# Three transformer blocks on one core: the modulation matrices read in column groups, a third of them later, the mLSTM between two gate projections, the first two norms turned before they are modulated

### What is the reference?

```python
# block 1
mod = silu(c) @ w_ada + b_ada                       # 1024 x 6144
sh1, sc1, gt1, sh2, sc2, gt2 = split(mod, 6)
h = rmsnorm(x, g_norm1) * (1 + sc1) + sh1
z = h @ w_in                                        # ten parts of 512 columns, and 8 gate columns
u = silu(layernorm(dwconv31(glu_a * sigmoid(glu_b)))); y_a = u @ w_conv_out
q, k = silu(dwconv4(q, k)); y_b = norm(mlstm(q, k, v, i, f)) * sigmoid(o) @ w_m_out
x = x + gt1 * ((sigmoid(g_a) * y_a + sigmoid(g_b) * y_b) @ w_out)
h = rmsnorm(x, g_norm2) * (1 + sc2) + sh2
x = rmsnorm(x + gt2 * moe(h), g_final)              # 32 experts, top 2 of the best group
# blocks 2 and 3: differential attention, then grouped attention; mod from ada_w_2[l] and ada_b_2[l]
for l, attention in enumerate((diff_attention, axial_gqa)):
    x = x + gt1 * attention(rmsnorm(x, norm1_g[l]) * (1 + sc1) + sh1)
    x = x + gt2 * swiglu(rmsnorm(x, norm2_g[l]) * (1 + sc2) + sh2)
```

### What was edited?

The modulation items become two chunks of 128 rows by 2048 columns, 8 KB runs. One such item feeds the four row groups of the output with four column groups, so four items give 2048 finished columns, at rows 0, 32, 64 and 96; the copy, the sum with ones and the bias matmul go, and DVE adds a loaded bias. These rows are transposed by TensorE straight to columns. Of the 36 items 24 stay in the first stage; eight come behind the second block's `a_qkv` (four of them behind the attention), four behind the third block's `b_qkv`. The norms 0 and 1 are scaled by the root in token-major form, transposed, and scaled and shifted by feature while they are copied out, on ACT and DVE; the experts' gathered rows are scaled and shifted at their copy. `w_in` items 8 and 9 stand between the heads of the mLSTM; the gates' small projection stands behind the first `w_in` item.

```diff
-    pairs = [1, 1, 2, 2, 2, 2, 2, 2, 1, 1]
+    after = [2, 3, 2, 3, 2, 3, 2, 3, 0, 0]
...
+            def ada_source(n):
+                l, c0, k0 = n // 12, n // 4 % 3 * 2048, 2 * (n % 4)
+                w = a["w_ada"][0] if l == 0 else a["ada_w_2"][l - 1]
+                return kxn(w)[:, k0:k0 + 2, c0:c0 + 2048]
...
             ada(0)
-            sp.dma_start(x[:, :, :], ...); ada(1)
-            sp.dma_start(mod[:, 0:FIRST, :], ... broadcast ...); sp.dma_start(gvec[:, :], ... broadcast ...)
-            ada(2)
+            for t in range(TT):
+                sp.dma_start(x[:, t, :], a["x"][0, t * P:(t + 1) * P, :]).then_inc(x_in, 16)
+            for n in range(1, 4):
+                ada(n)
+            w_in(0)
...
+            for n in range(24, 32):
+                ada(n)
             for j in range(2):
                 g = plan["a_o"] + j
...
+            def partial(n, o=None):
+                ...
+                for k in range(2):
+                    c = 2 * (n % 4) + k
+                    for q in range(4):
+                        last = pe.matmul(o[32 * q:32 * q + 32, :], csb[:, v + c, :], s[:, k, q * 512:(q + 1) * 512],
+                                         start=(c == 0), stop=(c == KC - 1))
-            def combine(m):
-                ...
+            def turn_rows(g):
+                pe.wait_ge(row_done, g + 1)
+                fill([(rows_at(g)[0:97, c * P:(c + 1) * P], c * P) for c in range(4)])
...
-            for hd in range(NH):
-                scores(hd)
-                if hd >= 1:
-                    numerator(hd - 1)
-            numerator(NH - 1)
+            scores(0)
+            scores(1)
+            w_in(8, 0, g)
+            channel_sum("lnvar", usq_ready, 1, cacc)
+            numerator(0)
+            scores(2)
+            w_in(8, 1, g)
+            numerator(1)
+            scores(3)
+            w_in(9, 0, g)
+            numerator(2)
+            w_in(9, 1, g)
+            numerator(3)
+            turn_rows(5)
...
             project_split("a_qkv", ...)
+            for n in range(24, 28):
+                partial(n, sc[0])
...
+            for n in range(28, 32):
+                partial(n, sc[0])
             pe.wait_ge(o_ready, 1)
             out_turn()
...
             project_split("b_qkv", ...)
+            read(pe, "bkv", 1)
+            for n in range(32, 36):
+                partial(n, acc[2])
...
+            def add_rows(g):
+                o = rows_at(g)[0:97, :]
+                dve.tensor_tensor(o, b[0:97, :], o, ALU.add).then_inc(row_done, 1)
...
+            def modulate(q):      # on DVE; ACT takes chunks 0, 1, 4 and 5
+                if q < 2:
+                    for c in (2, 3, 6, 7):
+                        dve.tensor_scalar(hT[:, c, :], turn_bank(q, c), gs[:, q, c:c + 1], shift_of(q)[:, c:c + 1],
+                                          ALU.mult, ALU.add).then_inc(ht_dve, 1)
```

More of the change, by code:

```diff
@@ L55, in stream_plan @@
 def stream_plan():
-    pairs = [1, 1, 2, 2, 2, 2, 2, 2, 1, 1]
-    assert FIRST + sum(pairs) == 18
-    plan = {f"ada{m}": 2 * m for m in range(FIRST)}
-    m, g = FIRST, 2 * FIRST
+    after = [2, 3, 2, 3, 2, 3, 2, 3, 0, 0]
+    assert 4 + sum(after) == 24
+    plan = {"ada0": 0}
+    plan.update({f"ada_item{n}": n for n in range(4)})
+    n, g = 4, 4
     for j in range(10):
@@ L64, in stream_plan @@
         g += 1
[L65 to L70, removed]
+        for _ in range(after[j]):
+            plan[f"ada_item{n}"] = g
+            n += 1
+            g += 1
+    for name, k in (("conv_out", 1), ("m_out", 1), ("w_out", 2), ("moe", 3 * NBLK), ("a_qkv", 6), ("ada6", 4), ("ada7", 4),
+                    ("a_o", 2), ("ffn0", 2 * FJ), ("b_qkv", 3), ("ada8", 4), ("b_o", 2), ("ffn1", 2 * FJ)):
         plan[name] = g
-        g += n
+        if name[0:3] == "ada":
+            plan.update({f"ada_item{4 * int(name[3]) + i}": g + i for i in range(4)})
+        g += k
     plan["end"] = g
-    return plan, pairs
+    return plan, after
 def gemm_plan():
@@ L81, in gemm_plan @@
     out += [(n, j, "act") for n in ("q", "k", "v", "o") for j in range(2)]
[L82 to L88, removed]
+    out += [("ga", j, "act") for j in range(4)]
+    out += [("lnsum", 0, "dve"), ("negg", 0, "dve"), ("negg", 1, "dve"), ("gb", 0, "act"), ("lnvar", 0, "act"),
+            ("num", 0, "dve"), ("negg", 2, "dve"), ("gb", 1, "act"), ("num", 1, "dve"), ("negg", 3, "dve"), ("gb", 2, "act"),
+            ("num", 2, "dve"), ("gb", 3, "act"), ("num", 3, "dve")]
     out += [(n, j, "dve") for n in ("ya", "yb", "wo") for j in range(4)]
@@ new lines, in ada, with w_in @@
+            def ada(n):
+                g = plan[f"ada_item{n}"]
+                load(slot(g, 2, 2048), ada_source(n), g)
+            def w_in(j):
+                g = plan[f"w_in{j}"]
+                c0 = j * 512 if j < 6 else j * 512 + 8
+                load(slot(g, KC, 512), kxn(a["w_in"][0])[:, :, c0:c0 + 512], g)
+            ada(0)
+            for t in range(TT):
+                sp.dma_start(x[:, t, :], a["x"][0, t * P:(t + 1) * P, :]).then_inc(x_in, 16)
+            for n in range(1, 4):
+                ada(n)
@@ L502, in _ @@
             sp.dma_start(wif, kxn(a["w_in"][0])[:, :, 6 * DC:6 * DC + 8]).then_inc(small_in, 16)
-            sp.dma_start(biases[0:6, :], a["b_ada"].rearrange("l (v d) -> (l v) d", d=D)).then_inc(bias_in, 16)
-            sp.dma_start(biases[6:18, :], a["ada_b_2"].rearrange("l (v d) -> (l v) d", d=D)).then_inc(bias_in, 16)
-            n = 2 * FIRST
+            n = 4
             for j in range(10):
[L507 to L510, removed]
+                if j:
+                    w_in(j)
+                for _ in range(pairs_after[j]):
                     ada(n)
@@ L625, in _, with load_bias @@
                                pattern=[[-1, P]], channel_multiplier=1).then_inc(ident_ready, 1)
[L627 to L632, removed]
-            settle()
+            step(pool.memset(part[:, :, :], 0.0))
+            step(pool.memset(eps6, RMS_EPS))
+            settle()
+            def load_bias(g):
+                l = g // 3
+                b = a["b_ada"][0, g % 3 * 2048:(g % 3 + 1) * 2048] if l == 0 else a["ada_b_2"][l - 1, g % 3 * 2048:(g % 3 + 1) * 2048]
+                if g >= 2:
+                    wait_stored(pool, g - 2)
+                if g >= 7:
+                    wait_stored(pool, g - 1)
+                if g >= 2:
+                    pool.wait_ge(tp_free, turned_rows[g - 1 if g >= 7 else g - 2])
+                pool.dma_start(rows_at(g)[0:97:32, :], b.rearrange("(q n) -> q n", q=4)).then_inc(bias_in[g % 2], 16)
+            load_bias(0)
+            load_bias(1)
             step(pool.memset(ones[:, :], 1.0))
@@ L693, in root @@
                 pool.tensor_tensor(n_out, tmp_, half[:, 0:1].to_broadcast([P, n]), ALU.pow).then_inc(done, 1)
[L695 to L703, removed]
-                    load_mod(0, 2)
[L705 to L716, removed]
-                    pool.dma_start(vrows[r0:r0 + 16, :], mod_dram[l, 3 * z:3 * z + 2, :].rearrange("v (c p) -> (v c) p", p=P))\
-                        .then_inc(vrows_in, 16)
+            for t in range(TT):
+                pool.wait_ge(sq_done, t + 1)
+                root(rstd[:, 0, t:t + 1], stat[:, 0, t:t + 1], stat2[:, 0, t:t + 1], D, RMS_EPS, rstd_done)
+            for g in range(6):
+                store_rows(g)
+                if g + 2 < 6:
+                    load_bias(g + 2)
+                if g == 1:
+                    load_mod(0, 2)
+                    load_gain(2)
+                if g == 2:
+                    for z, src in enumerate((mod_dram[0, 3, :], mod_dram[0, 4, :], a["g_norm2"][0, :])):
+                        if z == 0:
+                            wait_stored(pool, 1)
+                            wait_stored(pool, 2)
+                        pool.dma_start(pcol[:, z, :], src.rearrange("(p k) -> p k", k=KC)).then_inc(pcol_in, 16)
             pool.wait_ge(hm_var, 1)
@@ L723, in _ @@
             pool.wait_ge(merged, 1)
-            for v in range(3, 6):
-                load_mod(0, v)
-            norm_root(1)
+            load_mod(0, 5)
+            wait_x(pool, 1)
+            for t in range(TT):
+                pool.wait_ge(sq_done, squares_before[1] + 2 + t + 1)
+                step(pool.tensor_tensor(stat[:, 1, t:t + 1], st4[:, 0, t, 0:1], st4[:, 0, t, 1:2], ALU.add))
+                settle()
+                root(rstd[:, 1, t:t + 1], stat[:, 1, t:t + 1], stat2[:, 1, t:t + 1], D, RMS_EPS, rstd_done)
             step(pool.iota(iota, pattern=[[1, 2 * S]], base=0, channel_multiplier=0,
@@ L890, in norm_turn @@
-            def norm_turn(k):
-                for t in range(TT):
-                    pe.wait_ge(h_done, 2 * k + t + 1)
-                    for u in range(2):
-                        fill([(h[:, t, (4 * u + c) * P:(4 * u + c + 1) * P], c * P) for c in range(4)])
-                turned()
+                owed[0] += 1
```

(191 more changed lines are left out.)

407 lines of the change are left out of this document (179 added, 228 removed).

### What did one profiled run look like?

How to read it: one execution, slowest core, us unless ns; L and a number is a source line. 1 busy time by engine, 2 the same in 40 slices (tenths; PEclk the granted TensorE clock), 3 DMA queues, 4 the chain that set the end, 5 groups by cost and what they waited for, 6 DMA issues and landing times.

```text
span 1589.8 us, 19730 instructions
## 1 busy us (share of the span) xinstructions
PE 1389.1 (87%) x8076; PEld 929.1 (58%) x8076; DVE 648.6 (41%) x1075; ACT 382.3 (24%) x560; POOL 161.0 (10%) x213
## 2 busy tenths in 40 slices
PE   3899999878599989889889779769999995899997
PEld 1564233333565444444444368558999874799997
DVE  1327564342511111111111264666555557655555
ACT  1101100211110000000000153644333443543333
POOL 1000000100131312312212010000000010000000
PEclk8999999989699999999999989889999997999999
DMA  9889999913369999999999955103645751044630
GB/s 330 305 309 389 386 387 387 356 53 145 97 261 427 425 426 426 427 427 424 427 427 423 406 214 186 53 27 116 216 158 185 253 163 53 27 159 160 205 138 26
DMA packets 139003, 413.81 MB, mean 260 GB/s; under 512 B 5778, under 2 KB 51011, under 8 KB 122434
## 3 DMA queue, kind: packets, MB, share of 16 engines
q1 hardware_dynamic: 135906, 405.50, 66.3%
q0 software_dynamic: 2752, 6.46, 1.3%
q10 hardware_dynamic: 288, 1.05, 0.2%
HBM read 411.87 MB, written 1.11 MB: 260 GB/s over the span
## 4 chain that ended last, share of the span: by engine, by line
PE 57%; DMA 26%; DVE 8%; ACT 3%; SPq 3%; issue 2%; POOL 0%; POOLq 0%; DVEq 0%; ACTq 0%
DMA ring<-in_w_e_up 20%; PE bank L1344 14%; PE bank L926 8%; PE bank L1385 7%; PE bank L1149 6%; PE bank L971 6%; DMA ring<-in_w_in 5%; PE bank L962 4%; PE bank L861 2%; PE bank L1161 2%; SPq L469 2%; PE bank L1183 1%; PE bank L1135 1%; PE bank L818 1%; ACT hT L1657 1%
## 5 line engine op out<-in xcount | busy, mean ns | idle before, releaser
L1149 PE MATMUL bank<-ring,hT 128*64 128x256 f32 x2048 | 231.6, 382 | 24.8 <-DMA ring<-in_w_e_up 14.2
L1149 PEld LDWEIGHTS bank<-ring,hT 128*64 128x64 f32 x2048 | 145.0, 137 | 101.6 <-DMA ring<-in_w_e_up 23.7
L2381 DVE TENSOR_TENSOR ring_low<-ring,w_high_part 128x2048 fp32r<-128x2048 f32 x66 | 150.9, 2292 | 77.8 <-ACT w_high_part L1717 76.6
L1344 PE MATMUL bank<-h_high,w_high_part 128*128 128x256 f32 x640 | 179.5, 281 | 1.6 <-DVE ring_low L2381 1.6
L1344 PE MATMUL bank<-h_low,w_high_part 128*128 128x256 f32 x640 | 179.8, 281 | 0.0
L1344 PE MATMUL bank<-h_high,ring_low 128*128 128x256 f32 x640 | 179.7, 281 | 0.0
L1717 ACT CAST w_high_part<-ring 128x2048 fp32r<-128x2048 f32 x64 | 121.2, 1899 | 60.8 <-PE bank L1385 60.8
L1183 PE MATMUL bank<-ring,phase 128*64 128x512 f32 x512 | 118.3, 604 | 19.8 <-DMA ring<-in_w_e_down 16.6
L1344 PEld LDWEIGHTS bank<-h_high,w_high_part 128*128 128x128 f32 x640 | 120.9, 189 | 2.8 <-DVE ring_low L2381 2.0
L1344 PEld LDWEIGHTS bank<-h_low,w_high_part 128*128 128x128 f32 x640 | 120.2, 188 | 0.7
L1344 PEld LDWEIGHTS bank<-h_high,ring_low 128*128 128x128 f32 x640 | 120.3, 188 | 0.0
(11 more groups left out here) (391 smaller groups left out, 1910.3 us busy)
## 6 DMA issues: line engine op xcount, KB each, us to landing
ring<-in_w_e_gate SPq DMA_DIRECT2D x32, 2048.0 KB, 24.2
ring<-in_w_e_up SPq DMA_DIRECT2D x32, 2048.0 KB, 23.4
ring<-in_w_e_down SPq DMA_DIRECT2D x32, 2048.0 KB, 23.2
ring<-in_ada_w SPq DMA_DIRECT2D x24, 2048.0 KB, 19.2
ring<-in_f_w_in SPq DMA_DIRECT2D x44, 1024.0 KB, 6.5
ring<-in_w_ada SPq DMA_DIRECT2D x12, 2048.0 KB, 14.6
ring<-in_f_w_out SPq DMA_DIRECT2D x22, 1024.0 KB, 5.4
ring<-in_w_in SPq DMA_DIRECT2D x10, 2048.0 KB, 19.8
```

Source lines behind the costliest of these rows:

```text
L1149: last = pe.matmul(sc[0][64 * n:64 * n + 64, m * 256:(m + 1) * 256], xw[:, b % 2, k, :], s[:, k, n * 256:(n + 1) * 256], start=(k == 0), s ...
L1344: last = pe.matmul(sc[m][:, u * S:(u + 1) * S], w[z][:, k, u, :], (hhi, hlo)[y][:, k, :], start=(k == 0 and z == y), stop=(k == KC - 1 and ...
L2381: dve.tensor_tensor(unit(kind, g, ring_low), unit(kind, g), hi.bitcast(F32), ALU.subtract).then_inc(w_low, 1)
```

### How fast was the old version?

| what | value |
|---|---|
| time, median of 3 (lowest, highest) | 1601.77 us (1597.45, 1602.28) |
| the profiled execution: its own time, its span | 1591.85 us, 1589.8 us |
| mean granted TensorE clock | 0.962 |
| PE, PEld, DVE busy | 1389.1, 929.1, 648.6 us |
| ACT, POOL busy | 382.3, 161.0 us |
| read from memory | 411.87 MB, 260 GB/s over the span |

### What was predicted before the run?

The prediction took the first stage as bound by its loads, with TensorE close behind and becoming the bound after the change. 1601.8 us, less 91 gained, plus 10 given back, gave 1520 us, range 1502 to 1540.

### Did it help?

New time over old: 0.967, so faster.

The changed kernel takes 1546.2 us (median of four runs, 1542.2 to 1549.0) against 1599.6 us for the kernel before in the same comparison: 53 us less, ratio 0.967 (95% interval 0.9629 to 0.971).

The account below looks back on a forecast made before the run.

Parts of the forecast that it names:

- the stage becomes bound by TensorE: First stage: one w_in item and 2.5 others need about 18.5 us of TensorE, against 17 to 19 us of loads.
- where 239 had been put: End of the first stage: output projections start near 239 us instead of 328.7, a gain of 90 us.
- the first `w_in` product came 4 us sooner than forecast: Start of the first stage: first w_in product at about 39 us instead of 59.0, with broadcasts, four-step modulation and gates gone from ahead.
- the work up to the norm's sum: First stage: w_in items 0 to 7 cost 112 us, 20 modulation items 36, gates and turned rows 12; TensorE through at about 199.
- 65 us of loads go: First stage: taking twelve of 46 items out removes 25 MB, or 65 us of loads.
- the mLSTM with two `w_in` items inside takes 40 us: mLSTM and norm took 30 us, mostly idle; with 28 us of w_in 8 and 9 inside, both together take 40.
- 10 us are given back behind the stage: Blocks 2 and 3: the twelve moved items, partly hidden, and held-back a_o loads cost 10 us together.
- The other terms together: First stage and second norm: 90 us gained and 1 to 2 us more, entered as 91 us off the kernel time.
- the loads of `a_o`: Attention: six slots hold back the a_o loads, on which the casts wait; counted within the 10 us given back.
- idle time in the attention hides half or more: Blocks 2 and 3: attention leaves TensorE idle, so half or more of the twelve items' 21.4 us is hidden.

### Why was the prediction wrong, and where it was right?

**What made the kernel faster.** The first stage was bound by its loads, and twelve of its 36 modulation items, 25 MB, left it, while the others are loaded in longer runs. In the profiled executions the first output projection, `conv_out`, starts 86.4 us earlier. With twelve items put back into the first stage (the late ones left in place, and the change otherwise whole) it started 41.9 us later, and the kernel took 1587.8 us instead of 1546.2. With the loads also put back to runs of 2 KB it started 59.6 us later, and the kernel took 1602.2 us, the time of the kernel before. So 59.6 of the 86.4 us are items and runs together. The other 27 us, with a first `w_in` product at 35.1 us instead of 59.0, were not tried one by one.

**That the stage becomes bound by TensorE, at about 18.5 us for a `w_in` item and 2.5 modulation items: right.** The trace after has 13.8 us for the first and 1.8 us for each of the others, TensorE busy 96 of 96 us, and no load on the chain. The output projections started at 242.4 us where 239 had been put. That nearness is in part luck: the first `w_in` product came 4 us sooner than forecast (35.1 and not 39), the work up to the norm's sum took 164 us and not 160, and the mLSTM 43.5 and not 40.

**That 65 us of loads go: near the measure with the old runs, loose as an account of the gain.** Taking the twelve items out is worth 58.0 us at the start of `conv_out` when all runs are 2 KB, and 41.9 us when they are long. Long runs are worth 17.7 us with 36 items and 1.6 us with 24. Both relieve the same bound, so each is worth less when the other is there, and the items alone are nearly enough.

**That the mLSTM with two `w_in` items inside takes 40 us: 43.5 us, near, but not for the reason given.** The prediction took 30 us of mostly idle mLSTM and laid 28 us of products into it. With the two items put ahead of the mLSTM the kernel took 1549.8 us in its one execution, and `conv_out` started only 3.9 us later, since the newly ordered mLSTM takes 20.7 us by itself. So its idle time hid only about 4 us of them.

**That 10 us are given back behind the stage: this is the step that failed.** It was 39 us in the two profiled executions (87.0 us ahead at the first expert product, 47.7 at the end), and some 34 by the medians, if the first stage takes the same in each execution, since the profiled one of before was 8 us faster than its median. The other terms together were off by 4 us (87.0 us ahead at the first expert product where 91 had been put). The prediction named one place rightly, the loads of `a_o`, and sized it wrong; the other it did not have:

- The wait for `a_o`, the second block's output projection, on whose first half a cast ahead of the attention waits: 17 us, where it had been lumped with all else into 10. The ring has six slots, and eight modulation items stand in it between `a_qkv` and `a_o`. The slot of `a_o` came free 6.2 us after `a_qkv` was done, when TensorE had taken three of those items; three modulation loads, issued from 915.2 to 918.7 us, were still ahead of it (2.1 MB at 427 GB/s, 4.9 us each), and it landed 18.9 us later. With the second four items cut to a quarter of their bytes the wait ended 7.4 us earlier (8 us, counted from the end of `a_qkv`) and the kernel took 1535.2 us, 11 us less, some 4 us of that by a clock that stayed high elsewhere. The remaining 9 us of this piece are read from the issue times and not tried. The prediction counted the 1.8 us that an item costs TensorE and did not write down, load by load, when `a_o` would land.
- The end of each attention: 6.8 and 6.7 us, not in the prediction at all. Behind the projection ACT was to copy the turned modulation rows before it squared the new x, so squares that used to run beside the projection came behind it. TensorE stood for 5.2 us instead of 2.3, the granted clock was 0.50, the lower level of 1.2 GHz, in the turning of the norm, and its part on the chain took 4.6 instead of 2.5 us. Pause, row turning and norm turning are 5.3 us more a block; the other 1.5 and 1.4 us are the projections, whose clock was low in their first 6 us. With the copy behind the squares the pause was 2.7 us, 8.3 us of the two blocks came back, and the kernel took 1535.8 us. That the clock falls back when activity stops is what the Trainium skill says, "TensorE: Matmul & The Clock Gate", Part 1. This trace agrees in kind, with 0.50 behind the pause of 5.2 us and 1.00 behind 2.3 us. The length of the last pause does not settle it: ahead of the third block's first norm TensorE stood for 2.6 us in the changed kernel and in the one with the copy behind the squares, and the turning there ran at 0.66 in the first and at 1.00 in the second.
- The rest, about 9 us: 5 us between the first expert product and `a_qkv`, 3 us in the third block's attention, 1 us in each feed-forward stage. These were not tried. The experts go at the same pace (29.5 us for two blocks in both traces), so the 5 us lie in or around their first and last blocks; their cause is open.

**That idle time in the attention hides half or more of the twelve items' 21.4 us of products: right, but not what mattered.** The first four stand on the chain with 6.1 us. The stretch with the second four, from the first head's maximum to the start of `a_o`, took 44.0 us against 44.4 before, and the third block's attention, with the last four, 2.9 us more. In these kernels the price of the moved work was set mainly by the queues that it stands in, of loads and of ACT's instructions.

### What carries over to other kernels?

Work moved out of a bound stage can be paid for in queues more than in engine time, as here: write down for each in-order queue, the ring of loads first, what stood next in it and when that is now served. On an engine that works in order, a copy that waits for the last product of a stage should stand behind all that needs only the first half of it. And where two parts of a change relieve the same bound, undo each alone and both together; neither alone shows what the pair is worth.

### What did the runs show of the hardware?

Where loads bound the first stage, items of 2 KB runs (the modulation's rows 24 KB apart) moved at 387 GB/s and a mix of one `w_in` item in 2 KB runs with four in 8 KB runs at 412; the experts' loads in both traces reach 423 to 429. The Trainium skill, "DMA: Bandwidth & Descriptors", Specifications, puts the smallest transfer for line rate at 512 B; here 2 KB runs were still 6% below the 8 KB mix, and the measurement decides.

The cost of a low clock moves about. The same 96 matmuls of `b_o` took 22.3, 23.7, 22.1 and 22.1 us (before, after, with the short late loads, with the squares ahead of the copy), by whether the granted clock was low in their first 6 us (0.72 after, 1.00 in the others). A difference of 2 us in one such stage is not the edit's until the clock's rows have been read, and a piece of the chain is not the stage: the chain had 92 of these matmuls in two of the traces and all 96 in the others, which is 0.9 us that the engine did not save.
